# The context's attention and experts ahead of the latent's, whose mixer runs between the expert steps

## What was changed

The modulation of layer 0 alone goes first. The projection takes the context's tiles first. The attention stage runs the context's 32 steps, and between them the modulation products of layer 1 (six pairs of blocks) and the latent's head preparation. The output product, the normalization and the routing that follow are the context's alone, and its experts begin. The latent's 32 attention steps are placed at fixed picks of the expert steps 0 to 9 (`lat_picks`), its output product, residual and normalization in steps 10 to 13; the output weights are loaded a second time for it. The query weights get three slots instead of four, and routing pieces swap places within a step. Some broadcast row loads move from GpSimd's queue to SyncE's.

In all three phases the combining product is cut: instead of two products of 128x128 with 512 columns for each pick it has four of 64x64 with 512 columns, one in each quadrant of the array (`tile_position`). The diagonal is 128x64 instead of 128x128, with 8 buffers instead of 4, and the sum lies in PSUM with token halves in banks and column halves in partitions, so `add_y` has eight instructions for a tile instead of four.

```diff
-QSLOTS = 4
+QSLOTS = 3
 KEPT = 32
 RING = 8
-DIAGS = 4
+DIAGS = 8
...
+    c[:, C_HALF:C_HALF + HALF] = i[:, None] % HALF == np.arange(HALF)[None, :]
...
-    for layer in range(LAYERS):
-        stream_halves(f"ada{layer}", ada_w[layer], MOD_DIM)
+    stream_halves("ada0", ada_w[0], MOD_DIM)
     stream("attn_in", attn_w_in[0], ATTN_IN)
+    stream_halves("ada1", ada_w[1], MOD_DIM)
     stream("out0", attn_w_out[0], D)
...
-    n_ada = LAYERS * MOD_DIM // WBLK
+    n_first = LAYERS * MOD_DIM // WBLK + ATTN_IN // WBLK
     for n in range(len(blocks)):
-        slot = n % WSLOTS if n < n_ada else (n - n_ada) % (WSLOTS - 1)
+        slot = n % WSLOTS if n < n_first else (n - n_first) % (WSLOTS - 1)
...
+        ctx_first = tuple(range(LAT_TILES, TILES)) + tuple(range(LAT_TILES))
+        ctx_tiles, lat_tiles = ctx_first[:LAT_TILES], ctx_first[LAT_TILES:]
+        attn_steps = [(t, hd) for t in ctx_tiles for hd in range(ATTN_HEADS)]
+        lat_steps = [(t, hd) for t in lat_tiles for hd in range(ATTN_HEADS)]
...
-            ahead = []
+            ahead = [(f, 1, i)] if i < PEER_HEADS else []
+            beside = []
             if i + 2 < PEER_HEADS:
-                ahead.append((f, 0, i + 2))
+                beside.append((f, 0, i + 2))
             if i >= PHASE_STEPS - 2 and f + 1 < len(PHASES) and PHASES[f + 1][0] == PHASES[f][0]:
-                ahead.append((f + 1, 0, i + 2 - PHASE_STEPS))
-            beside = [(f, 1, i - 1)] if 1 <= i <= PEER_HEADS else []
+                beside.append((f + 1, 0, i + 2 - PHASE_STEPS))
             return ahead, beside
+        def routed_before(f, i):
+            if i:
+                return routed_in(f, i - 1)[1]
+            return routed_in(f - 1, PHASE_STEPS - 1)[1] if f == 1 else []
...
+        lat_picks = ([(0, k) for k in (1, 4, 7, 10, 13)] + [(i, k) for i in range(1, 8) for k in (3, 8, 13)]
+                     + [(i, k) for i in (8, 9) for k in (2, 6, 10, 14)])
+        lat_hook = {i * TOPK + k: m for m, (i, k) in enumerate(lat_picks)}
+        lat_mix = 10 * TOPK
+        def mix_hook(x):
+            return {lat_mix + 9: (0, 0), lat_mix + 17: (0, 1), lat_mix + 33: (1, 0), lat_mix + 41: (1, 1)}.get(x)
+        def ada_hook(i):
+            return (i // 5, i % 5) if i < 30 and i % 5 in (1, 3) else (None, None)
+        lat_units = [i for i in range(2, 32) if i % 5 in (0, 2, 4)][:10]
+        lat_piece = {i: divmod(n, 5) for n, i in enumerate(lat_units)}
+        lat_turn = {14: 0, 19: 1}
...
+                n = MOD_DIM // WBLK
+                for i in range(0, n, 2):
+                    ada_products(i, (i % 4, i % 4 + 1))
+                    if i:
+                        ada_folds(i - 2, (4, 5))
+                ada_folds(n - 2, (4, 5))
...
+                    p, at_i = ada_hook(i)
+                    if at_i == 1:
+                        ada_products(MOD_DIM // WBLK + 2 * p, (2, 3))
+                    if at_i == 3:
+                        ada_folds(MOD_DIM // WBLK + 2 * p, (2, 3))
+                    if i in lat_turn:
+                        turn_heads(lat_turn[i], (2, 3, 2))
...
+            def lat_unit(m):
+                if m == 0:
+                    for t in lat_tiles:
+                        for g in range(3):
+                            wait_drained(pe, ("qkT", t, g))
+                if 2 <= m < len(lat_steps) + 2:
+                    n = m - 2
+                    kind, _, _, _, v0 = head_rows(lat_steps[n][1])
+                    b = open_bank(pe, ("lo", n), 7)
+                    wait_drained(pe, ("lpT", n))
+                    for k in range(TILES):
+                        mm = pe.matmul(b[:, 0:HEAD_DIM], lat_probsT[:, n % 2, k * P:(k + 1) * P],
+                                       values[:, k, kind, v0:v0 + HEAD_DIM], start=(k == 0), stop=(k == TILES - 1))
+                    mm.then_inc(bank_filled[7], 1)
+                if 1 <= m < len(lat_steps) + 1:
+                    n = m - 1
+                    b = open_bank(pe, ("lpT", n), 6)
+                    wait_drained(pe, ("ls", n))
+                    for k in range(TILES):
+                        mm = pe.transpose(b[:, k * P:(k + 1) * P], lat_probs[:, n % 2, k * P:(k + 1) * P], ident)
+                    mm.then_inc(bank_filled[6], 1)
+                if m < len(lat_steps):
+                    t, hd = lat_steps[m]
+                    _, rows, q_at, k_at, _ = head_rows(hd)
+                    b = open_bank(pe, ("ls", m), 5)
+                    pe.matmul(b[:, :], hT0[rows, q_at, t * P:(t + 1) * P], kT[rows, k_at, :],
+                              start=True, stop=True).then_inc(bank_filled[5], 1)
+            def lat_product(n, t, piece):
+                j = (5, 6)[t]
+                if piece == 0:
+                    if t == 0:
+                        pe.wait_ge(lat_out_in, 16 * (n + 1))
+                    for half in range(2):
+                        wait_drained(pe, ("loT", t, half))
+                    open_bank(pe, ("lout", n, t), j)
+                for k in range(2 * piece, 2 * piece + 2):
+                    mm = pe.matmul(bank[j][:, :], hT0[:, k, t * P:(t + 1) * P], lat_out[:, k, :],
+                                   start=(k == 0), stop=(k == KC - 1))
+                if piece == 3:
+                    mm.then_inc(bank_filled[j], 1)
+            def lat_work(x):
+                if x in lat_hook:
+                    lat_unit(lat_hook[x])
+                for t in lat_tiles:
+                    if x == lat_mix + 2 + 2 * t:
+                        wait_drained(pe, ("lo", (t + 1) * ATTN_HEADS - 1))
+                        turn_tile("loT", lat_o, t, (5 + t, 7))
+                    if x == lat_mix + 52 + 8 * t:
+                        turn_tile("fT0", ffn_in, t, (5 + t, 7))
+                for piece in range(4):
+                    job = mix_hook(x - 2 * piece)
+                    if job:
+                        lat_product(*job, piece)
...
-                for half in range(2):
-                    mm = pe.matmul(bank[2 * s + half][:, :], diag[:, k % DIAGS, :],
-                                   v_rows[:, n % RING, half * WBLK:(half + 1) * WBLK],
-                                   start=first, stop=last, skip_group_check=True)
+                for r in range(2):
+                    rows = slice(r * HALF, (r + 1) * HALF)
+                    for half in range(2):
+                        c0 = half * HALF
+                        mm = pe.matmul(bank[2 * s + r][c0:c0 + HALF, :], diag[rows, n % DIAGS, :],
+                                       v_rows[rows, n % RING, half * WBLK:(half + 1) * WBLK],
+                                       start=first, stop=last, tile_position=(r * HALF, c0), skip_group_check=True)
...
+                        if f == 0:
+                            lat_work(i * TOPK + k)
...
-                turn_rows("hT0", h, TILES)
-                project("attn_in", hT0, ATTN_IN, lambda n: range(TILES))
+                for t in ctx_first:
+                    turn_tile("hT0", h, t)
+                project("attn_in", hT0, ATTN_IN, lambda n: ctx_first)
                 attention()
-                turn_rows("oT0", h, TILES)
-                mix_out(0, TILES, hT)
-                experts_start(0, TILES)
+                turn_rows("oT0", h, ctx_tiles)
+                mix_out(0, ctx_tiles, hT0)
+                experts_start(0, ctx_tiles)
...
+            def lat_loads():
+                j, m = turn["lo", len(lat_steps) - 1]
+                sp.wait_ge(bank_filled[j], m + 1)
+                for n in range(2):
+                    if n:
+                        j, m = turn["lout", 0, LAT_TILES - 1]
+                        sp.wait_ge(bank_filled[j], m + 1)
+                    sp.dma_start(lat_out, blocks[block_at["out0", n]][2]).then_inc(lat_out_in, 16)
+                    if n == 0:
+                        shift_and_scale(0, 3, 0)
+                sp.wait_ge(residual_ready, TILES)
+                sp.dma_start(gate_rows[:, 0, :], row(mod_dram[0, 0, 5, :], D)).then_inc(lat_gate, 16)
...
-                act.activation(diag[:, k % DIAGS, :], ident, ACT.Copy,
+                act.activation(diag[:, n % DIAGS, :], cst[:, C_HALF:C_HALF + HALF], ACT.Copy,
...
+                bias_loads(1)
+                store_mods(0)
+                shift_and_scale(0, 0, 1)
+                src = mod_dram[0, 0, 0:2, :].rearrange("a b -> (a b)")
+                pool.dma_start(mod_rows[:, 0, :, :].rearrange("p a b -> p (a b)"), row(src, 2 * D)).then_inc(lat_rows, 16)
+                for cond in (1, 0):
+                    gate(0, 2, cond)
+                pool.wait_ge(h_ready, LAT_TILES)
+                wait_bank(pool, ("hT0", LAT_TILES - 1, 1))
+                expert_rows(0, 1)
+                store_mods(1)
+                pool.wait_ge(residual_ready, LAT_TILES)
+                gate(0, 5, 1)
...
+                    p, at_i = ada_hook(i)
+                    if at_i == 1:
+                        copy_part(1, 2 * p)
```

(163 more changed lines are left out.)

563 lines of the change are left out of this document (306 added, 257 removed).

## What the kernel has to compute

```python
for layer in range(DEPTH):                       # DEPTH = 2
    sh1, sc1, g1, sh2, sc2, g2 = adaln(c, ada_w[layer], ada_b[layer])         # silu(c) @ w + b, 6 x 1024
    csh1, csc1, cg1, csh2, csc2, cg2 = adaln(c_ctx[None], ada_w[layer], ada_b[layer])
    h_lat = rmsnorm(x_lat, norm_mix[layer]) * (1.0 + sc1) + sh1
    h_ctx = rmsnorm(x_ctx, norm_mix[layer]) * (1.0 + csc1) + csh1
    # layer 0: latent queries attend to latent and context keys, context queries to context keys,
    #          16 heads of 64, then @ w_out; layer 1: gla_mixer
    x_lat = x_lat + g1 * y_lat
    f_lat = rmsnorm(x_lat, norm_ffn[layer]) * (1.0 + sc2) + sh2
    x_lat = x_lat + g2 * peer_ffn(f_lat, ...)
    if need_ctx:                                 # layer 0 only
        x_ctx = x_ctx + cg1 * y_ctx
        x_ctx = x_ctx + cg2 * peer_ffn(f_ctx, ...)
return rmsnorm(x_lat, final_norm)

def peer_ffn(h, w_query, sub_keys, u, v):        # 8 heads, 16 experts of 16384 for each token and head
    q = h @ w_query                              # 256 wide for each head
    # scores against 2 x 128 keys, top 16 of each half, top 16 of the 256 sums -> experts, gates
    act = gelu(einsum('td,thkd->thk', h, u[experts]))
    return einsum('thk,thkd->td', gates * act, v[experts])
```

## Where the time went without the edit

| what | value |
| --- | --- |
| median of 3 runs | 2978.61 us (2975.98 to 2983.9) |
| the profiled execution | 2973.8 us, span 2971.9 us |
| busy PE, DVE, ACT, POOL | 2361.3, 1672.2, 680.6, 1625.3 us |
| moved by DMA | 928.14 MB, mean 312 GB/s |
| first and last gather of `u` issued | 481.9 and 2919.5 us |
| 0 to 60, 60 to 128 us (modulation weights) | 378 and 410 GB/s |
| 240 to 393 us (heads and attention) | DMA share 0.11, PE busy 117.54, DVE 94.12 us |
| 393 to 455 us (output product) | DMA share 0.10, PE busy 59.82 us |
| 1840 to 1885 us (end of phase 1) | DMA share 0.74, PE busy 39.71 us |

### Its profile

How to read it: one execution, slowest core, us unless ns; L and a number is a source line. 1 busy time by engine, 2 the same in 40 slices (tenths; PEclk the granted TensorE clock), 3 DMA queues, 4 the chain that set the end, 5 groups by cost and what they waited for, 6 DMA issues and landing times.

```text
span 2971.9 us, 22503 instructions
## 1 busy us (share of the span) xinstructions
PE 2361.3 (79%) x6625; PEld 1118.5 (38%) x6625; DVE 1672.2 (56%) x4029; ACT 680.6 (23%) x1598; POOL 1625.3 (55%) x1575
## 2 busy tenths in 40 slices
PE   5598793888877888898887778898884888787777
PEld 1145552444332333444332323344542444332223
DVE  1416636788665456787755444103647788574442
ACT  0014531222222222222222222203111222221222
POOL 0000004777777777777777777100105777777774
PEclk9899996999999999999999999896676999999999
DMA  9921015999999999999999999313016999999997
GB/s 384 402 88 57 1 43 213 390 405 404 406 398 405 406 409 394 404 400 395 394 383 408 409 409 409 142 65 107 0 50 252 389 407 392 385 381 409 404 409 281
DMA packets 277671, 928.14 MB, mean 312 GB/s; under 512 B 27206, under 2 KB 51798, under 8 KB 276646
## 3 DMA queue, kind: packets, MB, share of 16 engines
q0 software_dynamic: 225184, 823.20, 70.7%
q1 hardware_dynamic: 52368, 103.50, 9.5%
HBM read 925.46 MB, written 1.15 MB: 312 GB/s over the span
## 4 chain that ended last, share of the span: by engine, by line
PE 38%; POOL 22%; DMA 19%; issue 10%; DVE 7%; ACT 2%; SPq 0%; DVEq 0%; ACTq 0%; POOLq 0%
PE bank L736 17%; POOL work L1171 11%; POOL work L1180 11%; DMA work<-in_peer_u,work 10%; PE bank L523 7%; DMA work<-in_peer_v,work 6%; PE bank L703 4%; DMA wring<-in_ada_w 3%; PE bank L537 3%; PE bank L656 1%; PE bank L595 1%; DVE work L1610 1%; PE bank L573 1%; PE bank L471 1%; ACT diag L1047 0%
## 5 line engine op out<-in xcount | busy, mean ns | idle before, releaser
L736 PE MATMUL bank<-work,diag 128*128 128x512 f32 x3072 | 1509.3, 636 | 427.2 <-ACT diag L1047 268.9
L1610 DVE CUSTOM_DVE_ANT_0 work<-work 128x1024 f32<-128x1024 f32 x768 | 936.5, 1225 | 667.6 <-DMA work<-in_peer_u,work 662.6
L736 PEld LDWEIGHTS bank<-work,diag 128*128 128x128 f32 x3072 | 585.9, 201 | 1253.2 <-issue 882.8
L1180 POOL DMA_INDIRECT work<-in_peer_v,work x768 | 795.4, 1036 | 252.7 <-issue 179.7
L1171 POOL DMA_INDIRECT work<-in_peer_u,work x768 | 800.6, 1042 | 234.0 <-issue 234.0
L1047 ACT ACTIVATE diag<-cst,mod_rows 128x128 f32<-128x128 f32 x768 | 291.9, 397 | 972.1 <-PE bank L736 745.2
L523 PE MATMUL bank<-wring,work 128*128 128x512 f32 (+1 forms) x544 | 217.8, 564 | 2.4 <-ACT work L886 2.4
L703 PE MATMUL bank<-wring,work 128*128 128x256 f32 x768 | 190.9, 405 | 4.2 <-ACT work L1029 2.3
L703 PEld LDWEIGHTS bank<-wring,work 128*128 128x128 f32 x768 | 160.0, 209 | 56.7 <-issue 34.5
L1127 POOL DMA_DIRECT2D mod_rows<-mod_dram x7 | 3.9, 552 | 316.8 <-PE bank L583 223.9
L523 PEld LDWEIGHTS bank<-wring,work 128*128 128x128 f32 x544 | 101.2, 197 | 118.6 <-issue 118.6
(11 more groups left out here) (185 smaller groups left out, 1638.7 us busy)
## 6 DMA issues: line engine op xcount, KB each, us to landing
wring<-in_ada_w SPq DMA_DIRECT2D x24, 2048.0 KB, 13.3
wring<-in_peer_wq SPq DMA_DIRECT2D x24, 1024.0 KB, 16.4
work<-in_peer_u,work POOLq DMA_INDIRECT x768, 7.9
work<-in_peer_v,work POOLq DMA_INDIRECT x768, 7.9
wring<-in_gla_w_in SPq DMA_DIRECT2D x6, 2048.0 KB, 7.9
mod_rows<-mod_dram POOLq DMA_DIRECT2D x7, 1024.0 KB, 5.7
wring<-in_attn_w_in SPq DMA_DIRECT2D x3, 2048.0 KB, 8.3
wring<-in_attn_w_out SPq DMA_DIRECT2D x2, 2048.0 KB, 7.8
```

The lines of the kernel that those rows point to most:

```text
L736: mm = pe.matmul(bank[2 * s + half][:, :], diag[:, k % DIAGS, :], v_rows[:, n % RING, half * WBLK:(half + 1) * WBLK], start=first, stop=la ...
L1180: pool.indirect_dma_start(v_rows[:, n % RING, :], None, expert_v, bass.IndirectOffsetOnAxis(idx[:, g % KEPT, k:k + 1], 0)).then_inc(v_in[n ...
L1610: dve.tensor_tensor_reduce(u_rows[:, m % RING, :], u_rows[:, m % RING, :], ffn_in[:, tiles[i // PEER_HEADS], :], 1.0, 0.0, ALU.mult, ALU.a ...
```

## Measured

Change in run time: -3.3%.

The changed kernel takes 2877.4 us (median of 4 runs, 2870.01 to 2892.18), the kernel before beside it 2977.3 us (4 runs): a ratio of 0.967 with a 95% interval of 0.9625 to 0.9715, or 99.9 us less. The profiled execution of after is the longest of its four, 2892.18 us with a span of 2890.2, so a difference of two profiled spans (81.7 us) is smaller than that of the medians.

What follows compares the result with a forecast made beforehand. Up to the first gather, TensorE work and handshakes bound the kernel with DMA mostly idle; in expert steps, full DMA engines. Sum: 2979 - 139 + 14 + 10 - 16 = 2848; forecast 2850 us, range 2805 to 2905.

Steps and rivals of the forecast that it cites:

- The first gather: First expert gather of layer 0: forecast near 343 us instead of 481.87, about 139 us less.
- The start of the projection: Before the projection: layer 0's modulation weights end near 63, 32 us more start it near 95, not 160.
- The length of the projection: Projection ahead of attention: takes 69 us as before, ending at 165.
- From the end of attention to the end of the output product: After the context's attention: two output tiles of about 14.5 us each instead of four.
- Attention with the modulation between its steps: Attention stage: context's part 58 us instead of about 135, 45 between steps, 10 ahead; end near 280, not 393.
- the routing: Between output product and first expert gather: 27 us, putting the first gather near 343.
- What was added to the expert steps of layer 0: Expert steps: 14 us for output weights and rows at 403 GB/s, 10 us more for three latent units per step.
- The quadrants: Combining product in four 64x64 pieces: if quadrants overlap, about 8 us less at each of two tails, 16 in all.
- trouble from the units on VectorE: Ten expert steps with latent units: VectorE falling behind, a milder loss; no size given, slower overall 0.05.
- The rival of 3450 us: Combining product: quadrant row halves don't overlap, a pick costs 3.5 us instead of 1.73, kernel some 3450; slower overall 0.05.

## Looking back

### Why the prediction was right, and which terms were off

The forecast was 2850 us in a range of 2805 to 2905, faster with a chance of 0.93; the time is 2877.4. The main cause is the one named: work left the stretch in which the DMA engines had little to do and went into expert steps that are limited by their gathers. The first gather went from 481.9 to 370.3 us, 111.6 us earlier, and every version that gained time has its first gather earlier; the one version without the new order (quadrants alone, first gather at 489.2) gained nothing. Undone in part, with layer 1's modulation products back in front, the first gather moved to 401.3 and the time to 2908.5 us. The forecast gain was 131 us and the medians are 99.9 us apart, so the terms deserve a look.

- The first gather was forecast at 343, a gain of 139 us, and came at 370.3. The terms as written (projection from 95 to 165, attention to 280, two output tiles of 14.5 us, 27 us of routing) add up to 336, so 7 us of the 343 have no term; against 336 the miss is 34 us, in three terms.
- The start of the projection, 95 forecast and 112.9 measured. The forecast took 125.62 us as the end of the modulation weights of both layers and halved it to 63. But that row of the chain is the landing of the 20th of 24 blocks; TensorE used the last two only from 144.0 on. The products of the twelfth block, the last of layer 0, stand in the timeline of TensorE before at 76.33 (`76.33 1.92 PE L471 MATMUL bank<-wring,work 128*32 128x512 f32 x16 [1.94 <-DMA wring<-in_ada_w]`), and in the changed kernel they start at 76.83. From there 36 us went by, not 32; TensorE's program turns all four tiles before the first projection, so that the latent's normalizations (99.09 to 110.87 for the four tiles) stand ahead of it too.
- The length of the projection, 69 us forecast and 82.9 measured. The 69 us are one piece of the chain before, with 160 of the 192 records; the other 32 follow it, to 242.6.
- From the end of attention to the end of the output product, 29 us forecast and 33.8 measured (309.64 to 343.4). Attention with the modulation between its steps (115 us forecast, 113.9 measured) and the routing (27 us, 26.9 from 343.4 on) came out as forecast.
- What was added to the expert steps of layer 0: 14 us of bytes and 10 us of latent attention units (one unit is one tile and head of the latent's attention, three to a step), less 8 us that the quadrants were to save at the tail, where the last combining products run on behind the last gather; 16 in all. The stretch from the first gather to layer 1's projection grew by 23.4 us. It moves 7.2 MB more, 17.8 us at 403 GB/s, and the tail gave 5.4. With 30 of the 32 latent heads left out the stretch is 8.6 us shorter. Together that is 21.0 of the 23.4 us.
- The quadrants were priced at 16 us, 8 at each of two tails, and as nothing else. At the tails they gave 5.4 us (from the last gather of `u` of layer 0, issued at 1840.6 before and 1754.9 after, to the end of the last product, at 1883.2 and 1792.1) and 4.0 us (from the last gather of `u` to the end, 52.4 and 48.4). In the old order they gained nothing: 2978.9 us beside 2972.0, a ratio of 1.0028 (0.9996 to 1.0059). But in the new order they are worth 40 us: with the old 128x128 product it took 2917.5 us. The step that failed is that only tails would feel TensorE. With the old product at 1.73 us a pick, two heads' query products and three latent units in a step, TensorE was busy 310 of 340 us. GpSimd, which issues the gathers, waited 38.8 us for it to free `v` buffers where it waits 6.1 with quadrants, and the rate fell from 393 to 363 GB/s; with 30 latent heads left out, the old product took 2883.5 us. The forecast looked for trouble from the units on VectorE alone; TensorE was the scarcer one, and the quadrants are what kept the cost of the units at 8.6 us instead of 33.0 (in the stretch from first gather to layer 1's projection). That 2877.4 lies in the range is in part luck: the 16 us stood in the sum for the tails, which brought 9.4. With the tails' part alone the time would have been some 2908 us (an estimate, 2917.5 - 9.4), outside the range.
- The rival of 3450 us, row halves that don't overlap, did not occur: three picks in a row take 2.74 us, 0.91 each, not 3.5.

In sum: the order alone gains 54.5 us (2972.0 to 2917.5), quadrants alone none, both together 99.9 us (2977.3 to 2877.4). That the two are worth more together than apart is what the sum had no term for.

### What to carry to other kernels

Work placed beside a transfer-bound stage is cheap only as long as the engine that frees the transfer's buffers keeps its slack: add the time of the added work to each engine's time per step, not only to the busiest-looking one, before placing them. A faster instruction on an engine that waits anyway measures as nothing, and can be worth tens of microseconds once other work has been moved there; so it is to be tried with the move, not only by itself. And when a stage's length or end is taken from a row of the chain, check against the count of records that the row is the whole of the stage, or its last: a piece of 160 records of 192 and the landing of block 20 of 24 cost this forecast most of its miss at the first gather.

### What the runs showed that was not expected

TensorE's mean granted clock fell with the quadrants, from 0.907 to 0.773 in this change, and to 0.776 with quadrants alone in the old order, where the kernel's time stayed the same: the engine waits more between picks, and part of its work runs at the 1.2 GHz level. The eight records of one pick took 2.03 us at a granted clock of 0.50 and 1.13 us at 1.00. In stretches of after (columns as in the earlier trace rows), each pick with the time ahead of it:

```profile
1756.24:1765.44 9.20, 5.63 (x33) 0.82 (x25) 4.93 (x8) 0.00 (x0) 7.06 (x8) 0.69 1.03 408
1765.44:1767.47 2.03, 1.98 (x8) 0.30 (x8) 0.78 (x1) 0.00 (x0) 1.68 (x2) 0.50 1.02 406
1770.30:1779.50 9.20, 7.63 (x56) 1.46 (x56) 0.49 (x4) 3.98 (x15) 6.60 (x7) 1.00 1.03 410
1779.51:1780.64 1.13, 1.09 (x8) 0.20 (x8) 0.00 (x0) 0.22 (x1) 0.94 (x1) 1.00 1.04 417
```

Ahead of the slow one TensorE had been busy 5.63 of 9.20 us, ahead of the fast one 7.63 of 9.20 us. Even 2.03 us is less than the time between two picks of gathers (2.55 us: those of `u` start at 1749.81, 1752.37 and 1754.92 us), so it costs nothing there.

VectorE pays for the quadrants' layout. The sum of a tile now lies in four pieces of 64 partitions and 512 columns, and an instruction on one takes what one on 128 partitions took: in the views of the multiplication by the gate, before:

```profile
L1584 DVE TENSOR_TENSOR bank<-bank,gate_rows x12: 693/700/700, 874.1 to 2958.4; 128x512 f32<-128x512 f32 x12
```

and after:

```profile
L1898 DVE TENSOR_TENSOR bank<-bank,gate_rows x24: 691/700/710, 768.2 to 2874.5; 64x512 f32<-64x512 f32 x24
```

So adding a tile takes eight instructions and 5.65 us (2.86 and 2.79 us at 1120.55 and 1123.44) where four of 0.7 us did it, in front of a step whose picks wait behind it.
